# Prompt attention: two key heads of a block in one step, their matmuls alternating between the halves of the array

## The chip, the core and the metric

The kernel runs on one core of one Trainium2 chip. The metric is device time in microseconds. A core has TensorE (matmuls, a 128 x 128 array), VectorE, ScalarE, GpSimd and SyncE; each works through its own list of instructions in order and waits on semaphores for the others. In the profile they are PE (with PEld for weight loads), DVE, ACT, POOL and SP.

## What is computed

One inference step of a decoder trunk with two layers, for a prompt of 512 tokens and eight decode tokens. In each layer an input projection feeds four parallel mixers (a short convolution A, a wide convolution B, sliding-window attention C, a gated linear attention D), which are merged by gates, and a feed-forward part follows. The change touches the prompt's part of C. Cut to that, the reference is:

```python
# blocks of 128 queries; keys of this block and of the one before; 8 query heads in 2 key heads x 4
s = jnp.einsum('bnqkgd,bnskd->bnkgqs', qb, kb) * (HEAD_DIM ** -0.5)      # HEAD_DIM = 64
valid = (delta >= 0) & (delta < WINDOW) & (kpos[:, None, :] >= 0)        # WINDOW = 128
s = jnp.where(valid[None, :, None, None], s, NEG_INF)
m = jnp.maximum(jnp.max(s, axis=-1), sink)
p = jnp.exp(s - m[..., None])
denom = jnp.sum(p, axis=-1) + jnp.exp(sink - m)
p = (p / denom[..., None]).astype(v.dtype)
o = jnp.einsum('bnkgqs,bnskd->bnqkgd', p, vb)
```

## The kernel before

The layer's weights stream through TensorE as 103 weight slots (`SLOTS`). In each slot one output chunk of 128 channels for all 520 tokens is accumulated by `product` (line 604): three products of rounded and rest parts, two halves of 260 tokens, eight channel tiles, 48 matmuls; a branch slot has four tiles and 24 matmuls. There are two accumulators, so slot n waits until VectorE has taken slot n - 2 out of PSUM. For each weight tile ScalarE makes the rounded part (line 959) and VectorE the rest (line 1264), one or two slots ahead.

Everything else is hung between the slots by hand: `side(n)` is called on each engine for slot n. On TensorE it comes behind the matmuls of slot n; on VectorE and ScalarE it comes ahead of the weight tiles of later slots and of taking out slot n. The wide convolution's steps (`TAPS_AT`) follow on VectorE behind that. Slots 14 to 25 are the short convolution's (VectorE has about 4 to 6 us of it in slots 22 and 23), 26 to 29 and 34 to 37 are gates (48 matmuls), 30 to 33 and 38 to 41 are branches (24 matmuls), 42 to 50 the inputs of D. `S_AV` is slot 13. The decode tokens' attention runs before the prompt's, from slot 17 (`SATT`) on.

The prompt's attention is cut into eight groups g: four blocks of 128 queries times two key heads, each with four query heads. The list `ATT` gives the slot of each group's first step; here slots 20, 22, 24, 26, 32, 34, 37 and 41. With a = ATT[g]:

- `side(a)`: TensorE makes the scores (line 698), four matmuls with 64 active rows (the key head's channels, in rows 0 to 63 or 64 to 127), into PSUM banks 0 and 1. A matmul in plain f32 shows as two instructions.
- `side(a + 1)`: VectorE scales and masks (line 1258, `prob<-m,cs`), takes the maximum (line 1375) and joins it with the sinks; ScalarE makes the exponentials, one instruction per head with its sum (line 942).
- `side(a + 2)`: VectorE normalises (line 1255, `prob<-prob,small`); TensorE waits for that and transposes the probabilities (line 711) into banks 2 and 3.
- `side(a + 3)`: ScalarE copies them to SBUF; TensorE multiplies by the values (line 687), 64 active columns (rows 0 to 63 or 64 to 127 of the output), 512 moving columns, into bank 2.
- `side(a + 4)`: ScalarE copies the result into q's place.

The first block has 128 keys, the others 256. Groups overlap: TensorE's scores of the next group stand right behind the transposes of the one before, where the slots say so.

Of the kernel before, what the change touches and what calls it, by code (L numbers as in the profile page):

```python
# [27 lines left out]
ALU = mybir.AluOpType  # L28
# [3 lines left out]
P = 128  # L32
# [114 lines left out]
ATT = [S_AV + n for n in (7, 9, 11, 13, 19, 21, 24, 28)]  # L147
# [75 lines left out]
def build(nc, wt, xt, gm, par, cst, glam_d, scan_d, kc, vc, scst, ccst, gst,  # L223
          yt, o_sc, o_scs, o_cc, o_ccs, o_k, o_ks, o_v, o_vs, o_g, o_gs):
    ctx = ExitStack()
    with ctx:
# [28 lines left out]
        prob = place("prob", [P, GROUP, 2 * P], offset=base)  # L255
        probt = place("probt", [P, 2, GROUP * P], offset=base + 2 * SL)
# [47 lines left out]
        rmax, nmax, lsum, esink, rl = sm(0, 4), sm(4, 8), sm(8, 12), sm(12, 16), sm(16, 20)  # L304
        smax, slsum, sesink, srl, snmax = (sm(20 + i, 21 + i, NQ) for i in range(5))
# [40 lines left out]
        def sem(name):  # L346
# [75 lines left out]
            "a_s": "scores, in banks 0 and 1",  # L422
# [3 lines left out]
            "a_t": "... transposed, in banks 2 and 3",  # L426
            "a_tc": "... in SBUF",
            "a_o": "values, in bank 2",
# [140 lines left out]
        with nc.Fori(0, DEPTH) as layer:  # L569
            with nc.Block() as block:  # L570
# [28 lines left out]
                def _(pe):  # L599
# [22 lines left out]
                    def side(n):  # L622
# [56 lines left out]
                        for g in range(NBLK * NKV):  # L679
                            blk, kv = g // NKV, g % NKV  # L680
                            rows = slice(kv * HEAD, kv * HEAD + HEAD)
                            k0 = 0 if blk else 1
                            if n == ATT[g] + 3:

                                pe.wait_ge(s["a_tc"], g + 1)
# [4 lines left out]
                        for g in range(NBLK * NKV):  # L690
                            blk, kv = g // NKV, g % NKV
                            rows = slice(kv * HEAD, kv * HEAD + HEAD)
                            k0 = 0 if blk else 1
                            if n == ATT[g]:
# [7 lines left out]
                                ins.then_inc(s["a_s"], 1)  # L702
                            if n == ATT[g] + 2:
                                pe.wait_ge(s["a_p"], g + 1)
                                if g:
                                    pe.wait_ge(s["a_out"], g)
                                else:
                                    pe.wait_ge(s["s_out"], 2)
                                for kc in range(k0, 2):
                                    for h in range(GROUP):  # L710
                                        ins = nc.tensor.transpose(m4[:, 2 + kc, h * P:h * P + P],  # L711
                                                                  prob[:, h, kc * P:kc * P + P], ident)
                                ins.then_inc(s["a_t"], 1)

                        if n == G_VT:
                            pe.wait_ge(s["a_out"], 8)
# [221 lines left out]
                def _(a):  # L938
# [49 lines left out]
                    def side(n):  # L988
# [38 lines left out]
                        for g in range(NBLK * NKV):  # L1027
                            blk, kv = g // NKV, g % NKV
                            rows = slice(kv * HEAD, kv * HEAD + HEAD)
                            k0 = 0 if blk else 1  # L1030
                            if n == ATT[g] + 3:
                                a.wait_ge(s["a_t"], g + 1)
                                for kc_ in range(k0, 2):
                                    act(probt[:, kc_], m4[:, 2 + kc_], name="a_tc" if kc_ == 1 else None)
                            if n == ATT[g] + 4:
                                a.wait_ge(s["a_o"], g + 1)
                                act(q[rows, :, blk * P:blk * P + P],
                                    m4[rows, 2].rearrange("p (h n) -> p h n", h=GROUP), name="a_out")
                            if n == ATT[g] + 1:
                                a.wait_ge(s["a_max"], g + 1)  # L1040
                                for h in range(GROUP):
                                    act(prob[:, h, k0 * P:2 * P], prob[:, h, k0 * P:2 * P], ACT.Exp,
                                        bias=nmax[:, h:h + 1], accum_out=lsum[:, h:h + 1])
                                act(esink, esink, ACT.Exp, "a_exp")
                        c = n - (ATT[-1] + 5)
                        if 0 <= c < KB:
                            if c == 0:
                                st.need(("a_out", 8))
# [202 lines left out]
                def _(dve):  # L1251
# [49 lines left out]
                    def side(n):  # L1301
# [58 lines left out]
                        for g in range(NBLK * NKV):  # L1360
                            blk, kv = g // NKV, g % NKV
                            w = slice(0 if blk else P, 2 * P)
                            width = w.stop - w.start
                            if n == ATT[g] + 1:
                                dve.wait_ge(s["a_s"], g + 1)
                                if g:
                                    dve.wait_ge(s["a_t"], g)
# [3 lines left out]
                                for b in range(2):  # L1371
# [4 lines left out]
                                st.need(tt(rmax, rmax, par_("sink", kv * GROUP, GROUP), ALU.max))  # L1376
                                tt(esink, par_("sink", kv * GROUP, GROUP), rmax, ALU.subtract)
                                st(nc.vector.tensor_scalar(nmax, rmax, -1.0, None, ALU.mult), "a_max")
                            if n == ATT[g] + 2:
                                dve.wait_ge(s["a_exp"], g + 1)  # L1380
# [512 lines left out]
```

## Time and profile before

| | us |
|---|---|
| median of 3 runs | 2107.91 |
| lowest and highest run | 2107.56, 2107.99 |
| span of the profiled execution | 2105.4 |
| TensorE busy in it | 2055.8 |
| VectorE busy in it | 1225.6 |
| ScalarE busy in it | 787.3 |

The rows below come from one profiled execution. Times in a timeline are counted from its start. A matmul's shown duration reaches some 0.1 to 0.3 us past the start of the next one, since matmuls are pipelined; busy time of a group counts overlaps once. PEclk is the granted share of TensorE's clock: 1.00 is 2.4 GHz, 0.50 is 1.2 GHz. The attention of layer 0 lies at about 155 to 320 us, that of layer 1 at about 1200 to 1365 us.

### The profile page before, as it was taken

What the parts mean: (1) busy time and instruction counts of PE and PEld (TensorE: products, weight loads), DVE (VectorE), ACT (ScalarE), POOL (GpSimd) and SP (SyncE); (2) the same over time, 40 slices, a digit from 0 to 9 for tenths busy, and PEclk for the clock granted to TensorE, in tenths of its full rate; (3) what the DMA queues carried; (4) which work ended last, traced back from release to release, by engine and by line L of the source; (5) the groups of instructions that cost most, each with busy time, mean ns of one, the idle gap of its engine ahead of it and who ended that gap; (6) DMA issues with size and microseconds to landing.
All of it is one profiled execution on the core that took longest, in us unless ns stands there. A gap on an engine that the chain in (4) does not pass through costs nothing.

```text
span 2105.4 us, 38895 instructions
## 1 busy us (share of the span) xinstructions
PE 2055.8 (98%) x16516; PEld 1996.7 (95%) x16516; DVE 1225.6 (58%) x1667; ACT 787.3 (37%) x1209; POOL 379.8 (18%) x238
## 2 busy tenths in 40 slices
PE   6999999999999999999989999999999999999998
PEld 6999889998999999999989989899989999999998
DVE  4897667754555454354539875687445565433445
ACT  4313533543543332233233144336435433422332
POOL 0694000311103000000308930002111030000003
PEclk9999999999999999999999999999999999999999
DMA  7524413222222222222445242222223222222223
GB/s 234 96 88 77 81 61 111 81 74 94 108 101 81 100 92 89 100 80 77 138 120 92 83 63 79 90 82 81 93 81 121 81 101 84 91 90 95 100 75 125
DMA packets 70038, 199.54 MB, mean 95 GB/s; under 512 B 41554, under 2 KB 42706, under 8 KB 51408
## 3 DMA queue, kind: packets, MB, share of 16 engines
q1 hardware_dynamic: 26144, 177.50, 25.4%
q10 hardware_dynamic: 43760, 20.11, 5.4%
q8 instruction: 102, 1.67, 0.3%
q14 instruction: 32, 0.26, 0.0%
HBM read 187.42 MB, written 12.29 MB: 95 GB/s over the span
## 4 chain that ended last, share of the span: by engine, by line
PE 43%; DVE 5%; issue 1%; ACT 1%; POOL 0%; DVEq 0%; POOLq 0%
PE acc L604 40%; DVE cacc L1258 1%; DVE wlo L1264 1%; PE m L698 1%; PE m L687 1%; DVE q L1255 1%; PE m L781 0%; ACT tmp L942 0%; DVE sct L1258 0%; PE m L711 0%; PE m L773 0%; PE m L618 0%; DVE gt L1255 0%; PE m L808 0%; PE m L818 0%
## 5 line engine op out<-in xcount | busy, mean ns | idle before, releaser
L604 PE MATMUL acc<-xhi,wlo 128*128 128x260 f32 x3680 | 755.5, 287 | 29.0 <-PEq L567 19.6
L604 PE MATMUL acc<-xhi,whi 128*128 128x260 f32 x3680 | 744.4, 284 | 0.0
L604 PE MATMUL acc<-xlo,whi 128*128 128x260 f32 x3680 | 743.5, 284 | 0.0
L604 PEld LDWEIGHTS acc<-xhi,wlo 128*128 128x128 f32 x3680 | 572.6, 190 | 47.0 <-issue 40.6
L604 PEld LDWEIGHTS acc<-xhi,whi 128*128 128x128 f32 x3680 | 570.3, 189 | 0.0
L604 PEld LDWEIGHTS acc<-xlo,whi 128*128 128x128 f32 x3680 | 570.0, 190 | 0.0
L1264 DVE TENSOR_TENSOR wlo<-raw,whi 128x1024 fp32r<-128x1024 f32 (+3 forms) x344 | 433.4, 1268 | 37.3 <-ACT whi L959 35.9
L959 ACT ACTIVATE whi<-raw 128x1024 fp32r<-128x1024 f32 (+3 forms) x344 | 332.0, 994 | 259.1 <-PE acc L604 198.2
L942 ACT ACTIVATE gt<-gt 128x520 f32<-128x520 f32 x226 | 144.3, 638 | 218.8 <-DVE gt L1255 213.9
L1255 DVE TENSOR_TENSOR gt<-acc,rstd 128x520 f32<-128x520 f32 x80 | 55.9, 698 | 218.1 <-PE acc L604 194.0
L604 PE MATMUL acc<-hhi,whi 128*128 128x260 f32 x704 | 141.5, 282 | 0.0
L604 PE MATMUL acc<-hlo,whi 128*128 128x260 f32 x704 | 141.5, 282 | 0.0
L604 PE MATMUL acc<-hhi,wlo 128*128 128x260 f32 x704 | 141.4, 282 | 0.0
L1258 DVE SCALAR_TENSOR_TENSOR cacc<-cfu,pr,cacc 128x512 f32<-128x512 f32 x180 | 137.3, 789 | 1.6
L1718 POOL TENSOR_SCALAR ssum<-cfu,pr 128x512 f32<-128x512 f32 x60 | 119.5, 1991 | 5.9
L1762 POOL TENSOR_TENSOR tmp<-x 128x520 f32<-128x520 f32 x2 | 2.1, 1053 | 656.0 <-DVE x L1681 656.0
L1649 DVE TENSOR_TENSOR gt<-acc,rstd 128x520 f32<-128x520 f32 x44 | 30.8, 700 | 134.0 <-PE acc L604 122.9
L604 PEld LDWEIGHTS acc<-hlo,whi 128*128 128x128 f32 x704 | 108.4, 188 | 0.0
L604 PEld LDWEIGHTS acc<-hhi,wlo 128*128 128x128 f32 x704 | 108.4, 188 | 0.0
L604 PEld LDWEIGHTS acc<-hhi,whi 128*128 128x128 f32 x704 | 108.3, 188 | 0.0
L604 PE MATMUL acc<-ohi,wlo 128*128 128x260 f32 x512 | 107.3, 291 | 0.5 <-DVE gt L1255 0.5
L604 PE MATMUL acc<-ohi,whi 128*128 128x260 f32 x512 | 103.4, 284 | 0.0
(224 smaller groups left out, 2167.2 us busy)
## 6 DMA issues: line engine op xcount, KB each, us to landing
raw<-in_wt SPq DMA_DIRECT2D x142, 1024.0 KB, 4.9
raw<-in_wt SPq DMA_DIRECT2D x16, 768.0 KB, 4.3
raw<-in_wt SPq DMA_DIRECT2D x16, 640.0 KB, 3.8
x<-yt ACTq DMA_DIRECT2D x2, 2080.0 KB, 9.5
yt<-x ACTq DMA_DIRECT2D x16, 260.0 KB, 2.1
x<-in_xt SPq DMA_DIRECT2D x4, 520.0 KB, 5.2
yt<-in_xt SPq DMA_DIRECT2D x1, 2080.0 KB, 16.2
s<-in_gs ACTq DMA_DIRECT2D x4, 512.0 KB, 3.5
```

Source lines behind the costliest of these rows:

```text
L604: ins = nc.tensor.matmul(out[:, h], a, b[:, h * TH:h * TH + TH], start=first and n == 0, stop=last and n == 2)
L687: ins = nc.tensor.matmul(m4[rows, 2], vb[:, blk - 1 + kc, rows], probt[:, kc], start=kc == k0, stop=kc == 1)
L698: ins = nc.tensor.matmul(m4[:, h // 2, (h % 2) * 256 + k0 * P:(h % 2) * 256 + 256], q[rows, h, blk * P:blk * P + P], kt[rows, (blk - 1 + k ...
L942: return st(nc.scalar.activation(out, in_, func, **kw), name)
L959: nc.scalar.activation(whi[:, ts, 0:length], raw[:, e, off:off + length], ACT.Copy)\
L1255: return st(nc.vector.tensor_tensor(out, in0, in1, op), name)
L1258: return st(nc.vector.scalar_tensor_tensor(out=out, in0=in0, scalar=scalar, in1=in1, op0=op0, op1=op1), name)
L1264: nc.vector.tensor_tensor(wlo[:, ts, 0:length], raw[:, e, off:off + length], whi[:, ts, 0:length].bitcast(F32), ALU.subtract)\
L1649: nc.vector.tensor_tensor(halves(t), acc_of(0), halves(rstd[:]), ALU.mult)\
L1718: st(nc.gpsimd.tensor_scalar(ssum[:, 0:SEQ], cfu[:, c, w:w + SEQ], par_("cc", c * W2 + w), None, ALU.mult))
L1762: nc.gpsimd.tensor_tensor(tmp[:, 0], x[:, 0], x[:, 0], ALU.mult).then_inc(s["ss_sq"], 1)
```

## The change

The eight groups become four steps, one for each block of 128 queries, with both key heads. The first steps stand in slots 22, 27, 32 and 37. In the scores the loop over the two key heads is inside the loop over four query heads, so that the instruction list goes from rows 0 to 63 to rows 64 to 127 and back; the scores fill all four banks, banks 0 and 1 for the first key head, 2 and 3 for the second. In the values the key head is inside the loop over key chunks, so that the list goes from columns 0 to 63 to 64 to 127 and back, both into bank 0. The softmax handles eight heads at once, and the buffers for the probabilities double; the transposed probabilities lie where the decode tokens' buffers were, so ScalarE now waits, ahead of its first copy, until the new caches have been written out (`kv_out`). The scores of a block wait until the result of the block before is out of PSUM. Branch C's rounded parts and the load of the first GLA states come four slots earlier, from slot 42 on.

```diff
-ATT = [S_AV + n for n in (7, 9, 11, 13, 19, 21, 24, 28)]
+ATT = [S_AV + n for n in (9, 14, 19, 24)]
...
-        prob = place("prob", [P, GROUP, 2 * P], offset=base)
-        probt = place("probt", [P, 2, GROUP * P], offset=base + 2 * SL)
+        prob = place("prob", [P, NKV * GROUP, 2 * P], offset=base)
+        probt = place("probt", [P, 2, NKV, GROUP * P], offset=base + 4 * SL)
...
+                            if n == ATT[blk] + 3:
+                                pe.wait_ge(s["a_tc"], blk + 1)
                                 for kc in range(k0, 2):
-                                    ins = nc.tensor.matmul(m4[rows, 2], vb[:, blk - 1 + kc, rows], probt[:, kc],
-                                                           start=kc == k0, stop=kc == 1)
+                                    for kv in range(NKV):
+                                        rows = slice(kv * HEAD, kv * HEAD + HEAD)
+                                        ins = nc.tensor.matmul(m4[rows, 0], vb[:, blk - 1 + kc, rows], probt[:, kc, kv],
+                                                               start=kc == k0, stop=kc == 1)
...
-                                if g:
-                                    pe.wait_ge(s["a_max"], g)
-                                for h in range(GROUP):
-                                    ins = nc.tensor.matmul(
-                                        m4[:, h // 2, (h % 2) * 256 + k0 * P:(h % 2) * 256 + 256],
-                                        q[rows, h, blk * P:blk * P + P],
-                                        kt[rows, (blk - 1 + k0) * P:(blk + 1) * P], start=True, stop=True)
+                                if blk:
+                                    pe.wait_ge(s["a_out"], blk)
+                                for h in range(GROUP):
+                                    for kv in range(NKV):
+                                        rows = slice(kv * HEAD, kv * HEAD + HEAD)
+                                        ins = nc.tensor.matmul(
+                                            m4[:, 2 * kv + h // 2, (h % 2) * 256 + k0 * P:(h % 2) * 256 + 256],
+                                            q[rows, h, blk * P:blk * P + P],
+                                            kt[rows, (blk - 1 + k0) * P:(blk + 1) * P], start=True, stop=True)
...
+                            if n == ATT[blk] + 2:
+                                pe.wait_ge(s["a_p"], blk + 1)
                                 for kc in range(k0, 2):
-                                    for h in range(GROUP):
-                                        ins = nc.tensor.transpose(m4[:, 2 + kc, h * P:h * P + P],
-                                                                  prob[:, h, kc * P:kc * P + P], ident)
+                                    for kv in range(NKV):
+                                        for h in range(GROUP):
+                                            ins = nc.tensor.transpose(m4[:, 2 * kc + kv, h * P:h * P + P],
+                                                                      prob[:, kv * GROUP + h, kc * P:kc * P + P], ident)
...
+                            if n == ATT[blk] + 3:
+                                if blk == 0:
+                                    a.wait_ge(s["kv_out"], 64)
+                                a.wait_ge(s["a_t"], blk + 1)
                                 for kc_ in range(k0, 2):
-                                    act(probt[:, kc_], m4[:, 2 + kc_], name="a_tc" if kc_ == 1 else None)
+                                    for kv in range(NKV):
+                                        act(probt[:, kc_, kv], m4[:, 2 * kc_ + kv],
+                                            name="a_tc" if kc_ == 1 and kv else None)
...
-                                for h in range(GROUP):
+                                for h in range(NKV * GROUP):
                                     act(prob[:, h, k0 * P:2 * P], prob[:, h, k0 * P:2 * P], ACT.Exp,
                                         bias=nmax[:, h:h + 1], accum_out=lsum[:, h:h + 1])
...
-                                for b in range(2):
+                                for b in range(4):
                                     sc_ = m4[:, b].rearrange("p (h n) -> p h n", h=2)[:, :, w]
                                     r = stt(prob[:, 2 * b:2 * b + 2, w], sc_, HEAD ** -0.5, mask, ALU.mult, ALU.add)
                                 st.need(r)
                                 st.need(st(nc.vector.reduce_max(rmax, prob[:, :, w], AX)))
...
-                                tt(prob[:, :, w], prob[:, :, w], rl.unsqueeze(2).broadcast_to([P, GROUP, width]),
+                                tt(prob[:, :, w], prob[:, :, w], rl.unsqueeze(2).broadcast_to([P, heads, width]),
                                    ALU.mult, "a_p")
```

## Rows read from the trace of the kernel before

**Rows 1.** The page: span, and TensorE's busy time, share and instructions.

```profile
span 2105.4 us, 38895 instructions
...
PE 2055.8 (98%) x16516; PEld 1996.7 (95%) x16516; DVE 1225.6 (58%) x1667; ACT 787.3 (37%) x1209; POOL 379.8 (18%) x238
```

**Rows 2.** TensorE's groups by line: busy us, mean ns, idle before, releasers.

```profile
L698 PE MATMUL m<-kt,q 64*128 64x256 f32 (+1 forms) x128 | 28.7, 365 | 0.0
L687 PE MATMUL m<-probt,vb 128*64 128x512 f32 x56 | 27.5, 607 | 0.0
...
L711 PE MATMUL m<-cs,prob 128*128 128x128 f32 x112 | 15.2, 274 | 3.4 <-DVE prob L1255 2.8 <-issue 0.6
```

**Rows 3.** Timelines of TensorE, single groups: start, us, engine, line, operation, count.

```profile
177.16 1.16 PE L698 MATMUL m<-kt,q 64*128 64x128 f32 x8
...
436.36 0.72 PE L793 MATMUL m<-gq,gk 64*128 64x128 f32 x8
...
215.66 1.93 PE L687 MATMUL m<-probt,vb 128*64 128x512 f32 x4
...
500.87 1.94 PE L808 MATMUL m<-vbd,tmp 8*64 8x512 f32 x8
```

**Rows 4.** Windows, one weight slot each: stretch, us, engines' busy time, PEclk, DMA.

```profile
217.52:223.35 5.83, 5.83 (x49) 5.83 (x49) 3.31 (x5) 2.40 (x4) 0.00 (x0) 1.00 1.12 46
194.01:199.96 5.95, 5.95 (x50) 5.81 (x49) 4.65 (x8) 2.74 (x9) 0.00 (x0) 1.00 0.02 4
242.67:245.66 2.99, 2.99 (x26) 2.99 (x26) 2.77 (x6) 0.00 (x0) 0.00 (x0) 1.00 0.00 0
```

**Rows 5.** Timeline, slots 38 and 39 of layer 0: softmax of the seventh group.

```profile
278.58 1.29 DVE L1258 SCALAR_TENSOR_TENSOR prob<-m,cs 128x512 f32<-128x512 f32 x2 [1.76 <-PE m L698]
...
279.90 1.22 DVE L1375 TENSOR_REDUCE small<-prob 128x4 f32<-128x1024 f32 x1
...
281.63 0.51 ACT L942 ACTIVATE prob<-prob,small 128x256 f32<-128x256 f32 x1 [3.51 <-DVE small L1378]
...
283.71 1.04 ACT L959 ACTIVATE whi<-raw 128x1024 fp32r<-128x1024 f32 x1
...
284.32 1.23 DVE L1255 TENSOR_TENSOR prob<-prob,small 128x1024 f32<-128x1024 f32 x1
...
285.60 1.09 PE L711 MATMUL m<-cs,prob 128*128 128x128 f32 x8 [1.10 <-DVE prob L1255]
```

**Rows 6.** TensorE's waits in the whole span: total us, times, longest us.

```profile
PE m L663 <- DVE qz L1335: 7.2, 2, 3.6
PE m L711 <- DVE prob L1255: 2.8, 4, 1.1
```

**Rows 7.** Timeline of VectorE in slots 22 to 24 of layer 0.

```profile
176.83 0.70 DVE L1255 TENSOR_TENSOR tmp<-acc,rstd 128x520 f32<-128x520 f32 x1
...
182.78 0.76 DVE L1258 SCALAR_TENSOR_TENSOR prob<-m,cs 128x256 f32<-128x256 f32 x2
183.57 0.69 DVE L1375 TENSOR_REDUCE small<-prob 128x4 f32<-128x512 f32 x1
...
186.29 0.69 DVE L1255 TENSOR_TENSOR tmp<-acc,rstd 128x520 f32<-128x520 f32 x1
...
190.75 0.69 DVE L1255 TENSOR_TENSOR prob<-prob,small 128x512 f32<-128x512 f32 x1
```

**Rows 8.** Windows of the stretches around stalls, and two of 96 weight matmuls.

```profile
139.30:142.70 3.40, 3.40 (x17) 3.07 (x15) 3.33 (x5) 0.00 (x0) 3.22 (x3) 0.50 0.27 43
...
1182.00:1187.20 5.20, 5.18 (x23) 4.85 (x24) 5.09 (x8) 0.00 (x0) 4.93 (x4) 0.50 0.48 161
...
285.00:286.50 1.50, 0.90 (x9) 0.90 (x9) 1.50 (x3) 0.00 (x0) 0.00 (x0) 1.00 1.01 426
...
163.74:176.63 12.89, 12.89 (x97) 12.89 (x97) 8.40 (x14) 3.76 (x11) 12.16 (x9) 0.89 0.23 81
296.35:308.00 11.65, 11.65 (x97) 11.65 (x97) 9.34 (x15) 4.07 (x11) 0.00 (x0) 1.00 0.01 3
```

More of the change, by code:

```diff
@@ L303, in sm @@
             return small[0:rows, a:b]
-        rmax, nmax, lsum, esink, rl = sm(0, 4), sm(4, 8), sm(8, 12), sm(12, 16), sm(16, 20)
-        smax, slsum, sesink, srl, snmax = (sm(20 + i, 21 + i, NQ) for i in range(5))
+        rmax, nmax, lsum, esink, rl = (sm(8 * i, 8 * i + 8) for i in range(5))
+        smax, slsum, sesink, srl, snmax = (sm(84 + i, 85 + i, NQ) for i in range(5))
         gdec = [sm(52 + 8 * p, 60 + 8 * p) for p in range(2)]
@@ L420, in build @@
             "s_out": "... in q's place",
-            "a_s": "scores, in banks 0 and 1",
+            "a_s": "scores of a block, all heads, in all banks",
             "a_max": "masked scores in SBUF, and their negated maximum",
@@ L425, in build @@
             "a_p": "probabilities",
-            "a_t": "... transposed, in banks 2 and 3",
+            "a_t": "... transposed, in all banks",
             "a_tc": "... in SBUF",
-            "a_o": "values, in bank 2",
+            "a_o": "values, in bank 0",
             "a_out": "... in q's place",
@@ L678, in side @@
                             ins.then_inc(s["s_pv"], 1)
-                        for g in range(NBLK * NKV):
-                            blk, kv = g // NKV, g % NKV
-                            rows = slice(kv * HEAD, kv * HEAD + HEAD)
+                        for blk in range(NBLK):
                             k0 = 0 if blk else 1
-                            if n == ATT[g] + 3:
-                                pe.wait_ge(s["a_tc"], g + 1)
+                            if n == ATT[blk] + 3:
+                                pe.wait_ge(s["a_tc"], blk + 1)
@@ L689, in side @@
                                 ins.then_inc(s["a_o"], 1)
[L690 to L694, printed above, removed]
-                                if g:
-                                    pe.wait_ge(s["a_max"], g)
-                                for h in range(GROUP):
-                                    ins = nc.tensor.matmul(
-                                        m4[:, h // 2, (h % 2) * 256 + k0 * P:(h % 2) * 256 + 256],
-                                        q[rows, h, blk * P:blk * P + P],
-                                        kt[rows, (blk - 1 + k0) * P:(blk + 1) * P], start=True, stop=True)
[L702 to L706, printed above, removed]
+                            if n == ATT[blk]:
+                                if blk:
+                                    pe.wait_ge(s["a_out"], blk)
@@ L713, in side @@
                                 ins.then_inc(s["a_t"], 1)
                         if n == G_VT:
[L716 removed]
+                            pe.wait_ge(s["a_out"], NBLK)
                             for b in range(NBLK):
@@ L1047, in side @@
                             if c == 0:
-                                st.need(("a_out", 8))
+                                st.need(("a_out", NBLK))
                                 a.wait_ge(s["s_out"], 2)
@@ L1359, in side @@
                                 st(nc.vector.tensor_copy(q[r, :, SEQ:T], o[:, kv]), "s_out")
-                        for g in range(NBLK * NKV):
-                            blk, kv = g // NKV, g % NKV
+                        for blk in range(NBLK):
                             w = slice(0 if blk else P, 2 * P)
                             width = w.stop - w.start
[L1364 to L1367, printed above, removed]
+                            heads = NKV * GROUP
+                            if n == ATT[blk] + 1:
+                                dve.wait_ge(s["a_s"], blk + 1)
+                                if blk:
+                                    dve.wait_ge(s["a_t"], blk)
                                 else:
@@ L1375, in side @@
                                 st.need(st(nc.vector.reduce_max(rmax, prob[:, :, w], AX)))
[L1376 to L1377 removed]
+                                st.need(tt(rmax, rmax, par_("sink", 0, heads), ALU.max))
+                                tt(esink, par_("sink", 0, heads), rmax, ALU.subtract)
                                 st(nc.vector.tensor_scalar(nmax, rmax, -1.0, None, ALU.mult), "a_max")
[L1379 to L1380 removed]
+                            if n == ATT[blk] + 2:
+                                dve.wait_ge(s["a_exp"], blk + 1)
                                 st.need(tt(lsum, lsum, esink, ALU.add))
                                 st.need(st(nc.vector.reciprocal(rl, lsum)))
[L1383 removed]
+                                tt(prob[:, :, w], prob[:, :, w], rl.unsqueeze(2).broadcast_to([P, heads, width]),
                                    ALU.mult, "a_p")
```

19 lines of the change are left out of this document (8 added, 11 removed).

## The prediction

> **What bounds the kernel now.** I read the page first: the execution lasts 2105.4 us and TensorE is busy for 2055.8 us of it [rows 1]. So time is won only where TensorE works less, and lost wherever it stands still. The views of TensorE's own groups come next: the prompt's scores keep it busy for 28.7 us, the value matmuls for 27.5 us, the transposes of the probabilities for 15.2 us, and 3.4 us of standing still lie directly before those transposes, nearly all of it behind VectorE's normalisation of the probabilities [rows 2]. These are the sums over both layers: 2 x 8 groups (four blocks, two key heads). The view of waits says the same of the transposes, four waits of at most 1.1 us, and names another wait that the change doesn't touch, 3.6 us for the decode tokens' query in each layer; it is used below as a measure [rows 6].
>
> So there are two questions. What do 28.7 + 27.5 us of half-filled array cost when the halves take turns? And is VectorE's and ScalarE's softmax for twice as many heads still done before TensorE asks for it?
>
> **What the alternation gives.** Scores use 64 rows of the array, values 64 of its columns. Before, all matmuls of a group sit on the same half. Eight instructions of scores with 128 keys take 1.16 us; eight of another stage, whose list goes from one row half to the other, take 0.72 us at the same shape [rows 3]. The display starts them in pairs: of 1.16 us some 0.28 is a fixed end, so 0.88 against 0.44, a half. For column halves, four value instructions of 512 columns take 1.93 us, and eight of 512 columns in the decode tokens' state update, spread over both column halves, take 1.94 us [rows 3]: twice the work in the same time. That row has 8 active array rows where the values have 128, so it is the nearest row and not the thing itself. I take a half for both: 28.7/2 + 27.5/2 = 28.1 us gained. The bounds: nothing gained on the values (13.75 us less) if 128 rows behave otherwise; and 1.16/0.72 = 1.6 in place of 2, which gives 56.2 x (1 - 1/1.6) = 21 us, if the fixed part comes back in every group.
>
> The Trainium skill (TensorE: Matmul & The Clock Gate, "Measured speedup vs the span model") reports 2.38 times for three column tiles and 3.07 for four row tiles, some 0.79 of the full factor; by that estimate two halves give 1.6 and the gain is 21 us. The rows above show both: 1.6 with the fixed end of a short group, 2.0 in the long one.
>
> Smaller terms. A weight slot of 48 matmuls takes 5.95 us behind a scores group and 5.83 us behind values [rows 4]; scores and transposes stand before twelve such slots per layer now and before eight afterwards, so 8 x 0.12 = 1.0 us over both layers. The 3.4 us before the transposes go, since those waits are replaced by the new ones that are counted next. Sum of gains: 28.1 + 3.4 + 1.0 = 32.5 us.
>
> **What the softmax of eight heads costs in delay.** VectorE masks, takes the maximum and hands over; ScalarE makes one exponential per head; VectorE normalises; only then can TensorE transpose, two slots after the scores. Now TensorE has two slots of other work in between. The seventh group of layer 0 shows the chain of four heads with 256 keys [rows 5]: two maskings 278.58 to 279.90, 1.32 us; maximum 1.22; ScalarE from 281.63 to 283.71, 2.08 us; normalisation 1.23; TensorE starts at 285.60 after standing for 1.10 us.
>
> With eight heads, counted from E, the end of the block's own weight slot: the scores take 1.95 us (as long as one group now, by the halving) and VectorE starts 0.1 later, at E + 2.05. Masking is four operations in place of two, 2.55 us (0.61 each and 0.1 for the last one's end). The maximum over 2048 elements: the rows for 512 and 1024 elements are 0.69 and 1.22 [rows 5, 7], 0.53 per 512, so 2.28. The small operations and the hand-over take 0.5 as now (the maximum ends at 281.12, the first exponential starts at 281.63). The exponentials start at E + 7.4 and take 8 x 0.495 + 0.1 = 4.1: E + 11.5. Sum and reciprocal 0.4, normalisation over 2048 elements 2.3 (0.69 for 512, 1.23 for 1024) [rows 5, 7]: probabilities at E + 14.3 with a hand-over of 0.1.
>
> TensorE meanwhile has its scores (1.95) and the next two slots; a slot of a gate has 48 matmuls and takes 5.83 to 5.95 us, one of a branch 24 and takes 2.99 [rows 4]. That gives, per layer:
> - block 1 (slot 27, next two slots both gates): 1.95 + 5.95 + 5.83 = 13.7, so it stands for 0.6 us
> - block 2 (32, then a branch and a gate): 1.95 + 2.99 + 5.83 = 10.8, so 3.5 us
> - block 3 (37, then two branches): 1.95 + 2.99 + 2.99 = 7.9; VectorE enters 0.1 later after its convolution steps, so 6.5 us
> - block 0 (22) has 128 keys, so half the width, but VectorE is in the short convolution there. From its start on slot 22 to the end of a normalisation for four heads it works without a break from 176.83 to 191.44 (190.75 + 0.69), 14.6 us [rows 7]. Eight heads add two maskings (0.7), 0.53 for the maximum and 0.54 for the normalisation: 16.4. TensorE has 1.1 + 5.95 + 5.83 less some 0.2 by which VectorE starts behind the end of the slot, an estimate: 12.7. It stands for 3.7 us.
>
> Together 14.3 per layer, 28.6 us for two. Nothing on TensorE hides them: all its instructions stand in one queue behind the wait. Behind it VectorE and ScalarE catch up, so nothing of theirs comes late afterwards. The copies after the transposes (four of about 0.5 us on ScalarE) reach the value matmuls of block 1 within 0.2 us of need, behind a branch slot; left at nothing, up to 0.5 us in all. The added wait of ScalarE for the new caches' DMA stands in slot 25, seven slots after these DMAs are issued in slot 18, with only weight conversions queued behind it; at nothing. The load of the first GLA states and branch C's rounding come four slots earlier; both have slots to spare, at nothing.
>
> **What the standing does to the clock.** A stall of 3.6 us for the decode tokens' query comes before the row at 139.30 and before the one at 1182.00; after them TensorE works 3.40 us and 5.18 us at 0.50 of its clock, the lower level of 1.2 GHz; around the stall of 1.10 us (row at 285.00) the clock is 1.00 [rows 6, 8]. The price: 96 matmuls take 12.89 us at a mean clock of 0.89 against 11.65 at full [rows 8]; 0.11 lost at half speed is 2.84 us at half, so 0.44 us per us, 1.5 and 2.3 us for the two stalls, 1.9 on average. Six of the new stalls are 3.5 us or longer: 11.4 us. The bounds are 0 and, for all eight, 2.3 each, 18.4. The same row at 163.74 is a slow stretch behind the decode tokens' sixteen tiny value matmuls and the first scores group; that neighbour moves two slots away, so it may vanish (3 us in two layers) or not; I take half, 1.5.
>
> **Sum.** -32.5 + 28.6 + 11.4 - 1.5 = +6.0 us on the profiled execution of 2105.4, whose span the median of 2107.91 exceeds by 2.5 us that the change doesn't touch: 2107.9 + 6.0, so 2113.9 us, 0.28% slower. The matmul time falls by what it should, and TensorE gives it back by standing.
>
> **Rivals.**
> - Faster: the clock stays up. The stalls come as counted, but no slow stretch follows, and the one behind the decode tokens goes: -32.5 + 28.6 - 3 = -6.9, 2101.0 us. For it: the 1.10 us stall left the clock alone. Against: both 3.6 us stalls brought it down. It decides below a clock cost of 0.9 us per long stall. 0.12.
> - No change: only the two stalls of 6.5 us cost clock, 2 x 2.3 = 4.6, and the stretch behind the decode tokens stays: -32.5 + 28.6 + 4.6 = +0.7, 2108.6 us. For it: 3.5 and 3.7 lie close to the one measured length, and the hand count of a stall is good to perhaps 0.5 us. 0.20.
> - The halves overlap by 1.6 only: the gain is 21 and not 28.1, 2121.0 us. For it the short row of 0.72; against it the long one of 1.94. The Trainium skill's page named above comes to this by its own figures. 0.10.
> - The clock stays low for longer, since transposes and not weight slots follow a stall: eight times 2.3, and nothing back behind the decode tokens: -32.5 + 28.6 + 18.4 = +14.5, 2122.4 us. 0.10.
> - That the change doesn't alternate at all is excluded: the loop over the heads is inside the loop over queries and over key chunks.
>
> **How the numbers follow.** The forecast has 0.48; its own spread, from the clock's two prices and half a us per stall, is 2109 to 2119. The least that a measurement can tell from no change here is about 0.2%, 4.2 us: below 2103.7 is faster, above 2112.1 slower. Faster 0.12. Same: the second rival and 0.10 of the forecast's lower end, 0.30. Slower: 0.38 of the forecast and the two dear rivals, 0.58. The range from 2102 to 2122 leaves out most of the faster rival and of the dearest one.
>
> **What would show it.** Right: scores near 14.4 and values near 13.8 us of busy time; four waits per layer before the transposes of about 3.7, 0.6, 3.5 and 6.5 us, named by VectorE's write of the probabilities; the stretches behind the long ones at 0.50. Wrong: values still at 27 us (column halves don't overlap with 128 rows); waits before the transposes under 10 us a layer (a row of four heads doesn't scale as I did); a granted clock of 1.00 right behind the stalls.

## The result: slower by 0.36%

| | before | after |
|---|---|---|
| median of 7 runs each, same chip | 2106.25 us | 2113.46 us |
| lowest and highest run | 2100.95, 2107.99 | 2110.85, 2114.1 |
| time of the profiled execution | 2107.91 us | 2114.1 us |
| its span | 2105.4 us | 2112.3 us |
| TensorE busy in it | 2055.8 us | 2035.2 us |

The ratio of the times is 1.0036, with a 95% interval of 1.0026 to 1.0045. The kernel is 7.2 us slower by the medians; the prediction had 6.0 us.

The page of the kernel after, its span and its busy times, answers to [rows 1]:

```profile
span 2112.3 us, 38801 instructions
...
PE 2035.2 (96%) x16516; PEld 1991.2 (94%) x16516; DVE 1219.3 (58%) x1611; ACT 780.8 (37%) x1193; POOL 381.3 (18%) x238
```

TensorE works 20.6 us less with the same 16516 instructions, and yet the span is 6.9 us longer: it stands 27.5 us longer. Where both come from is in its groups by line (busy us, mean ns, then idle time before them and what ended it), which answer to [rows 2]:

```profile
L708 PE MATMUL m<-cs,prob 128*128 128x128 f32 x112 | 21.6, 370 | 28.9 <-DVE prob L1254 28.9
L698 PE MATMUL m<-kt,q 64*128 64x256 f32 (+1 forms) x128 | 14.3, 363 | 0.0
L687 PE MATMUL m<-probt,vb 128*64 128x512 f32 x56 | 13.8, 607 | 0.0
```

Scores (L698) and values (L687) are halved, from 28.7 and 27.5 us, with as many instructions of the same mean length: they now run two at a time. The transposes (L708) are preceded by 28.9 us of standing in place of 3.4, all of it ended by VectorE's normalised probabilities. The transposes themselves take longer too, 21.6 us in place of 15.2, though nothing of them was changed; that is the clock, as the next rows show.

The waits of TensorE after (total us, times, longest), which answer to [rows 6]. The wait for the decode tokens' query, the measure from which the clock was priced, is as long as it was:

```profile
PE m L708 <- DVE prob L1254: 28.9, 8, 6.4
...
PE m L663 <- DVE qz L1334: 7.2, 2, 3.6
```

But what follows it is not as it was. In layer 1 the same stall of 3.59 us was followed by a clock of 0.50 before (the row at 1182.00 in [rows 8]) and is followed by 1.00 now, as the start of the query's matmuls and the window from there show:

```profile
1186.23 1.96 PE L663 MATMUL m<-kts,qz 128*64 128x128 f32 x16 [3.59 <-DVE qz L1334]
```

```profile
1186.23:1190.00 3.77, 3.77 (x32) 3.60 (x33) 3.70 (x5) 0.00 (x0) 3.59 (x3) 1.00 0.30 56
```

The softmax of block 3 in layer 0, from the timeline (start, us, engine, line, operation, in brackets the idle time before it), answers to [rows 5]. The block's own weight slot ends at 277.37, where its scores begin:

```profile
277.37 2.00 PE L698 MATMUL m<-kt,q 64*128 64x256 f32 x16
...
279.41 2.48 DVE L1257 SCALAR_TENSOR_TENSOR prob<-m,cs 128x512 f32<-128x512 f32 x4
...
281.93 2.29 DVE L1374 TENSOR_REDUCE small<-prob 128x8 f32<-128x2048 f32 x1
...
284.73 0.51 ACT L939 ACTIVATE prob<-prob,small 128x256 f32<-128x256 f32 x1 [4.55 <-DVE small L1377]
...
288.78 1.04 ACT L956 ACTIVATE whi<-raw 128x1024 fp32r<-128x1024 f32 x1
...
289.35 2.29 DVE L1254 TENSOR_TENSOR prob<-prob,small 128x2048 f32<-128x2048 f32 x1
...
291.69 3.68 PE L708 MATMUL m<-cs,prob 128*128 128x128 f32 x16 [6.39 <-DVE prob L1254]
295.02 0.78 PE L604 MATMUL acc<-ohi,wlo 128*128 128x260 f32 x2
...
298.90 1.94 PE L687 MATMUL m<-probt,vb 128*64 128x512 f32 x8
```

Read it from the top: scores for 2.00 us, masking 2.48, maximum 2.29, eight exponentials from 284.73 to 288.78, normalisation 2.29, and TensorE starts its transposes at 291.69, which is 14.32 us after 277.37. It has stood for 6.39 us by then. The transposes then take 3.33 us (291.69 to 295.02), and the weight slot of 24 matmuls behind them 3.88 us (295.02 to 298.90), where such a slot took 2.99 before [rows 4].

The windows of the kernel after (stretch, us, busy time of PE, PEld, DVE, ACT and POOL with their instructions, granted clock, DMA). The first two lie behind the stalls of blocks 2 and 3, the third is the transposes of block 1, the last is the stretch behind the decode tokens' value matmuls, the one at 163.74 in [rows 8]:

```profile
252.49:259.32 6.83, 6.00 (x28) 6.01 (x29) 4.97 (x6) 4.21 (x8) 0.00 (x0) 0.50 0.13 19
290.04:296.87 6.83, 5.17 (x24) 5.18 (x25) 4.00 (x4) 1.46 (x4) 0.00 (x0) 0.50 0.01 2
226.39:228.11 1.72, 1.72 (x16) 1.72 (x17) 1.72 (x3) 1.10 (x2) 0.00 (x0) 1.00 0.24 95
162.44:174.15 11.71, 11.71 (x98) 11.57 (x97) 7.27 (x9) 1.07 (x1) 11.16 (x7) 1.00 0.27 90
```

The first two windows begin inside the stalls, 0.8 and 1.7 us before their ends; from there the clock is 0.50 for 6.83 us, so 16 transposes take 3.33 us there; behind block 1's stall of 0.61 us it is 1.00 and sixteen take 1.72. Behind the decode tokens 96 weight matmuls take 11.71 us at a clock of 1.00, where they took 12.89 at 0.89: the slow stretch is gone.

The 20.6 us less of work are 14.4 and 13.7 saved on scores and values and 2.6 behind the decode tokens (12.89 less 11.71 in layer 0, 13.13 less 11.71 in layer 1), against 6.4 more for the transposes and 4.8 more for the six weight slots behind long stalls (34.6 us in place of 4 x 5.93 and 2 x 3.05); the remaining 1.1 us is a net of several terms. The largest are 2.4 us less for the decode tokens' query matmuls and the 96 weight matmuls behind them in layer 1, where the clock stayed up, and 1.6 us more for one stretch at a clock of 0.50 in the part of layer 1 where D's matmuls run. The kernel before has two such stretches there, this one has three, and no stall comes before them:

```profile
1512.00:1515.40 3.40, 3.40 (x17) 3.40 (x17) 1.84 (x2) 1.99 (x4) 0.00 (x0) 0.50 0.01 2
```

The 27.5 us more of standing are 28.9 - 3.4 before the transposes, and 1.9 at the decode tokens' own transposes, in this one execution (2.1 us in place of 0.2; in the runs below that wait is 0.4 to 0.6). These 1.9 us are the other side of the 2.4: TensorE comes earlier to a wait that ends when VectorE is done.

### The profile page after: what moved, and what is told of

It is laid out like the page before. It is cut to its first block and busy times, and to the rows that moved or that the text cites. A ratio compares the mean times of both kernels' runs of the same rounds, so it can differ in the third digit from the quotient of the medians.

```text
span 2112.3 us, 38801 instructions
## 1 busy us (share of the span) xinstructions
PE 2035.2 (96%) x16516; PEld 1991.2 (94%) x16516; DVE 1219.3 (58%) x1611; ACT 780.8 (37%) x1193; POOL 381.3 (18%) x238
```

## Experiments

The theory: alternating halves the attention matmuls; the loss is VectorE's and ScalarE's softmax for eight heads, which no longer fits into two slots, and the slow clock that follows when TensorE stands. Six kernels, each made from the kernel after, test the parts of it. The ratios are to the kernel before, run on the same chip in the same session (medians 2105.99 us for the first four, 2108.0 for the last two).

### Is it the alternation? Both heads in one step, but one half after the other

The values come first in the code, the scores second:

```diff
-                                for kc in range(k0, 2):
-                                    for kv in range(NKV):
+                                for kv in range(NKV):
+                                    for kc in range(k0, 2):
                                         rows = slice(kv * HEAD, kv * HEAD + HEAD)
                                         ins = nc.tensor.matmul(m4[rows, 0], vb[:, blk - 1 + kc, rows], probt[:, kc, kv],
                                                                start=kc == k0, stop=kc == 1)
...
-                                for h in range(GROUP):
-                                    for kv in range(NKV):
+                                for kv in range(NKV):
+                                    for h in range(GROUP):
                                         rows = slice(kv * HEAD, kv * HEAD + HEAD)
                                         ins = nc.tensor.matmul(
```

> Both loops swapped: the matmuls of the first key head all come before those of the second, in scores (eight instructions per half) and values (four per half; two in the first block). Nothing else differs from the changed kernel. Theory (the order in the list is what lets the halves work at once): scores back to about 28.7 us and values to about 27.5 us of busy time, 28 us in all, less about 2 us since TensorE comes later to the wait of block 0; about 2139 us. Rival (TensorE takes instructions for the other half from further down its list, so having both heads in one step is enough): values stay at 13.8 us, scores between 14.4 and 28.7, and the time between 2113 and 2128 us.

Measured: 2120.64 us, ratio 1.0065 (1.0048 to 1.0082), 7.2 us above the kernel after. The groups by line, columns as above:

```profile
L698 PE MATMUL m<-kt,q 64*128 64x256 f32 (+1 forms) x128 | 21.2, 363 | 0.0
...
L687 PE MATMUL m<-probt,vb 128*64 128x512 f32 x56 | 13.8, 607 | 0.0
```

The rival came out. The values stay at 13.8 us whatever the order, and the scores lie halfway between 14.3 and 28.7. They are 6.9 of the 7.2 us. That the rest nearly cancels in the profiled executions is chance: the waits before the transposes and the transposes take 2.2 us less (27.7 and 20.6), and three stretches at a clock of 0.50 where D's matmuls run in layer 0, of which the kernel after has none there, take 4.6 us more. Why halfway is seen in one group: sixteen instructions, eight for each half. Here is its row in the timeline, and three windows of 0.70 us in it, counting the score instructions alone; then two such windows of the group at 277.37 in the kernel after:

```profile
277.91 2.96 PE L698 MATMUL m<-kt,q 64*128 64x256 f32 x16
```

```profile
278.00:278.70 0.70, 0.70 (x4) 0.61 (x5) 1.00 0.00 0
279.00:279.70 0.70, 0.70 (x9) 0.67 (x8) 1.00 0.00 0
280.00:280.70 0.70, 0.70 (x5) 0.41 (x3) 1.00 0.00 0
```

```profile
277.50:278.20 0.70, 0.70 (x8) 0.63 (x10) 1.00 0.00 0
278.20:278.90 0.70, 0.70 (x10) 0.63 (x8) 1.00 0.00 0
```

One half alone shows 4 or 5 instructions in 0.70 us, two halves show 8 to 10. The starts of the single instructions in the trace agree: the first five lie 0.22 to 0.32 us apart, a sixth starts 0.01 us behind the fifth, six more by 279.63 about 0.11 apart, and the last four 0.22 apart. So with eight of one half ahead of eight of the other, four run alone, then four run beside the second half's first four, then that half's last four run alone: twelve steps in place of eight, 2.96 us in place of 2.00. TensorE takes up instructions for the free half from further down its list, but only about four down. The Trainium skill (TensorE: Matmul & The Clock Gate, "The mechanism") says that matmuls start strictly in the order of the list; these rows speak against that for two halves of the array. What makes the halves overlap is therefore that both heads stand in one step. The strict alternation is worth about 7 us, all of it in the scores.

### Is the slow clock caused by the standing? Useless matmuls in the stalls

```diff
+HOLD = (30, 0, 26, 40)
...
                             if n == ATT[blk] + 2:
+                                pe.wait_ge(s["acc_out"], n)
+                                for i in range(HOLD[blk]):
+                                    nc.tensor.matmul(acc[:, (n + 1) % 2, 0, 0:248], whi[:, TILE_OF[n][0][0] % 4, 0:P],
+                                                     xhi[:, 0, 0:248], start=True, stop=True)
                                 pe.wait_ge(s["a_p"], blk + 1)
```

The matmuls fill most of the stalls of blocks 0, 2 and 3; their results are overwritten unused.

> The changed kernel with 30, 26 and 40 weight matmuls without use (248 columns) ahead of the wait for the probabilities in blocks 0, 2 and 3, into the accumulator of the next slot, once VectorE has emptied it. They fill about 3.5, 3.0 and 4.6 us of the stalls of 3.9, 3.5 and 6.4 us, so the time at which the probabilities arrive is the same, and TensorE hardly stands. Theory (the slow transposes and slots behind the stalls are the clock that falls because TensorE stood): granted clock near 1.00 there, transposes from 21.6 to about 13 us, slots back to 5.9 and 3.0, about 13 us in all; about 2100 us. Rival (transposes and slots behind a wait are slow for another reason, or the dummies delay TensorE as much as they save): 2112 us or more.

Measured: 2105.39 us, ratio 0.9991 (0.998 to 1.0002), 8 us less than the kernel after, with 192 matmuls more. The groups by line, and the windows of two filled stalls (blocks 0 and 3 of layer 0):

```profile
L707 PE MATMUL acc<-xhi,whi 128*128 128x248 f32 x192 | 23.1, 277 | 2.4 <-DVE mg L1259 2.4
L713 PE MATMUL m<-cs,prob 128*128 128x128 f32 x112 | 14.4, 277 | 6.1 <-DVE prob L1259 4.2 <-issue 1.9
```

```profile
186.59:191.50 4.91, 4.45 (x40) 4.26 (x39) 4.74 (x10) 2.12 (x5) 0.00 (x0) 1.00 0.44 185
282.50:289.50 7.00, 6.55 (x57) 6.35 (x57) 5.11 (x7) 3.39 (x12) 0.00 (x0) 1.00 0.42 150
```

The clock is 1.00 in both windows, and the transposes are back from 21.6 to 14.4 us. The weight slots behind the stalls are too, as the windows of the slots behind blocks 0 and 3 show, first in the kernel after and then in this one:

```profile
192.54:199.33 6.79, 6.79 (x51) 6.65 (x49) 2.65 (x4) 2.56 (x4) 0.00 (x0) 0.86 0.31 104
...
295.02:298.90 3.88, 3.88 (x26) 3.74 (x24) 0.00 (x0) 3.01 (x5) 0.00 (x0) 0.76 0.00 0
```

```profile
191.50:197.43 5.93, 5.93 (x51) 5.79 (x50) 3.38 (x5) 2.56 (x4) 0.00 (x0) 1.00 0.15 25
...
289.48:292.54 3.06, 3.06 (x28) 2.92 (x26) 0.63 (x1) 2.78 (x5) 0.00 (x0) 1.00 0.02 5
```

So the standing itself brought the clock down, and working through it keeps the clock up. The full 12 to 13 us of the clock don't come back, since the filling overshoots: the useless matmuls and the waits that are left, 23.1 + 2.4 + 6.1 = 31.6 us, replace 28.9 us of standing and so cost 2.7.

### Are the stalls worth what they last? The later steps one slot later

```diff
+LATE = [1, 1, 1, 2]
...
-                            if n == ATT[blk] + 2:
+                            if n == ATT[blk] + LATE[blk] + 2:
                                 pe.wait_ge(s["a_p"], blk + 1)
...
-                            if n == ATT[blk] + 2:
+                            if n == ATT[blk] + 2 + (blk == NBLK - 1):
...
-                        c = n - (ATT[-1] + 5)
+                        c = n - (ATT[-1] + 7)
```

The first edit is that of the transposes; ScalarE's copies and the values (+ 3) and the results (+ 4) get the same LATE. The second is VectorE's normalisation, later for block 3 alone, the third branch C's rounded parts.

> The changed kernel with the transposes, copies, values and results one slot later for blocks 0 to 2 and two slots later for block 3, whose normalisation on VectorE is also one slot later; branch C's rounding two slots later. Theory (the stalls are the softmax of eight heads, 14.3 us after the block's slot, against two slots of other work, and the slow clock follows from them): with a third slot TensorE has 16.6 to 19 us of other work, for block 3 about 13.9 with three branch slots; the waits before the transposes go from 28.9 to under 2 us, the transposes from 21.6 to about 13 us, the slots behind them lose about 5 us of slow clock; about 2072 us, and faster than the kernel before by the 32 us that the prediction counted as gains. Rival (the wait only moves: to the scores of the next block, to the copies, or to the slots that VectorE takes out late): over 2095 us.

Measured: 2081.47 us, ratio 0.988 (0.9863 to 0.9896), 32.0 us less than the kernel after. The groups by line:

```profile
L688 PE MATMUL m<-probt,vb 128*64 128x512 f32 x56 | 14.0, 616 | 1.2 <-ACT probt L940 1.2
L709 PE MATMUL m<-cs,prob 128*128 128x128 f32 x112 | 13.5, 272 | 0.0
```

No wait is left before the transposes, and they take 13.5 us: 8.1 of the 21.6 us in the kernel after were the clock. The direction was right and the amount 9 us short of the expectation. What came instead is in the waits of this kernel, in the timeline of slot 31 of layer 0, with the window behind that row, and in the timeline of block 3's softmax:

```profile
PE acc L605 <- issue: 12.2, 3, 9.6
...
PE acc L605 <- DVE mg L1255: 2.4, 2, 1.2
```

```profile
227.25 0.28 PE L605 MATMUL acc<-ohi,wlo 128*128 128x260 f32 x1 [1.94 <-issue]
```

```profile
227.00:232.00 5.00, 4.75 (x25) 4.17 (x26) 0.52 (x1) 1.24 (x2) 0.00 (x0) 0.66 0.31 128
```

```profile
272.93 2.29 DVE L1375 TENSOR_REDUCE small<-prob 128x8 f32<-128x2048 f32 x1
...
276.74 0.69 DVE L1255 TENSOR_TENSOR mg<-acc,gt 128x520 f32<-128x520 f32 x1
...
280.35 2.29 DVE L1255 TENSOR_TENSOR prob<-prob,small 128x2048 f32<-128x2048 f32 x1
```

```profile
277.49 0.51 PE L605 MATMUL acc<-ohi,wlo 128*128 128x260 f32 x2 [1.19 <-DVE mg L1255]
```

VectorE takes a branch slot's result out of PSUM 1.2 us late in each layer (mg at 276.74). What stands in its way is the masking and the maximum of block 3's eight heads; the normalisation, at 280.35, comes only behind it. ScalarE's copies are 0.6 us late in each layer (probt); and at the branch slots' beginning TensorE stands for 1.94 us in layer 0 and 0.70 in layer 1 on nothing that the profile names (the "issue" row has 9.5 us in the kernel after). Behind the 1.94 us the clock is at 0.50 for part of the 5 us shown, 0.66 in the mean. These account for some 6 us of waits and 1.7 of clock. In the profiled execution there are, besides, two stretches of 3.4 us at 0.50 in each layer where D's matmuls run (the kernel after: none and three), 1.5 us more in sum. The cause of the unnamed wait isn't shown; the last section says what the trace suggests.

### The same with block 3's normalisation at its old place

The edit against the kernel just shown:

```diff
-                            if n == ATT[blk] + 2 + (blk == NBLK - 1):
+                            if n == ATT[blk] + 2:
```

> As the run with later transposes, but VectorE's normalisation of block 3 stays two slots behind the scores. Theory (VectorE's list is in order, so while it waits there for the exponentials, at E + 11.5 us, and normalises until E + 14.3, it doesn't take out slot 39; TensorE ends slot 40 at about E + 10.9 and needs that accumulator for slot 41): a wait of about 4 us per layer at a weight slot, plus 2 us of clock, so 8 to 12 us above the run with later transposes, about 2082 us. Rival (VectorE is off the path, its place doesn't matter): the same time as that run.

Measured: 2087.55 us, ratio 0.9915 (0.9898 to 0.9931), 6.1 us above the kernel above. The wait for VectorE, in the waits of this kernel:

```profile
PE acc L605 <- DVE mg L1255: 7.7, 4, 2.7
```

It grows from 2.4 to 7.7 us, which is 5.3 of the 6.1: the two waits of 1.2 us stay, and one of 2.7 us comes in each layer. A VectorE step that waits for the exponentials holds up what is queued behind it on VectorE, here the taking out of a branch slot's result, and TensorE stands for its accumulator: the wait isn't removed by moving TensorE's own step alone. The expected cost was higher, 8 to 12 us: a wait of 4 us per layer came as 2.7, and a slow clock followed in one layer only. In layer 0 the clock is 1.00 behind the 2.7 us, in layer 1 it is 0.50 for 3.4 us from 1318.2 on.

### One number: block 3 in slot 41, where two long slots follow

```diff
-ATT = [S_AV + n for n in (9, 14, 19, 24)]
+ATT = [S_AV + n for n in (9, 14, 19, 28)]
```

> One number differs from the changed kernel: block 3 starts in slot 41 and not 37, so that two slots of 48 matmuls and not two branch slots follow its scores. Theory (the stall is 14.3 us less the work that follows): its stall goes from 6.4 to 0.6 us, like block 1's, and the slow clock behind it goes, 2 us; 2 x 7.8 us less, about 2098 us, faster than the kernel before. Rival (the last block stalls for what VectorE does there, convolution steps and, from slot 42 on, three of them per slot): its stall stays above 3 us, 2105 us or more.

Measured: 2094.07 us, ratio 0.9935 (0.9919 to 0.9952). The start of block 3's transposes in layer 0, and the group over both layers:

```profile
302.20 1.97 PE L708 MATMUL m<-cs,prob 128*128 128x128 f32 x16 [0.61 <-DVE prob L1254]
```

```profile
L708 PE MATMUL m<-cs,prob 128*128 128x128 f32 x112 | 19.2, 340 | 17.3 <-DVE prob L1254 17.3
```

The stall of 6.39 us becomes 0.61, just as block 1's with the same two long slots behind it, and its transposes are at full speed (1.97 shown). The waits fall by 11.6 us and the time by 19.4 against the kernel after. Of the surplus 2.4 us are in the transposes (21.6 to 19.2) and 1.6 in the decode tokens' wait; 2.8 is not in the profile at all, since the profiled execution is the slowest of the four and its span is 16.6 us shorter, not 19.4; the rest was not traced to rows. This one number makes the change a gain of 0.65% in place of a loss.

### All of it: transposes three slots behind the scores, four for block 0, and block 3 in slot 41

```diff
+ATT = [S_AV + n for n in (8, 14, 19, 28)]
+LATE = [2, 1, 1, 1]
...
+                        c = n - (ATT[-1] + 6)
```

with the normalisation two slots behind the scores everywhere, and transposes, copies, values and results later by LATE as above.

> The steps in slots 21, 27, 32 and 41, transposes three slots behind the scores (four for block 0), the normalisation two slots behind everywhere; branch C's rounding from slot 47. Block 3 then has three slots of 48 matmuls behind its scores in place of three branch slots, block 0 one slot more for ScalarE's copies. Theory (what was left in the run with later transposes were two places: values of block 0 behind ScalarE's copies, 0.6 us, and a branch slot of block 3 behind VectorE's taking out of slot 38, 1.2 us): both go, 3.6 us for two layers, about 2077 us where that run had 2081.5. Rival (what is left lies elsewhere, in the waits for nothing that the profile shows): 2081 us.

Measured: 2075.22 us (2074.2 to 2076.32), ratio 0.9848 (0.9832 to 0.9865): 1.5% faster than the kernel before. Its page's line, and its groups by line:

```profile
span 2072.9 us, 38803 instructions
...
PE 2023.4 (98%) x16516; PEld 1980.3 (96%) x16516; DVE 1221.3 (59%) x1611; ACT 780.3 (38%) x1193; POOL 380.3 (18%) x238
```

```profile
L699 PE MATMUL m<-kt,q 64*128 64x256 f32 (+1 forms) x128 | 14.3, 363 | 0.0
L688 PE MATMUL m<-probt,vb 128*64 128x512 f32 x56 | 13.8, 607 | 0.0
L709 PE MATMUL m<-cs,prob 128*128 128x128 f32 x112 | 13.5, 272 | 0.0
```

No row of the prompt's attention is waited for any more, and TensorE works 32.4 us less than before. The time is 32.8 us less than before in the same session; the prediction had counted 32.5 us of gains. That these agree so closely is luck in part. Of the 32.5 the 3.4 us of waits came back in other places (2.5 us at a branch slot that the profile doesn't name, 0.6 for VectorE at a weight slot, 0.3 at the decode tokens' transposes); in return the transposes, in half as many groups, take 13.5 us where they took 15.2, and the slow stretch behind the decode tokens is gone. The change was worth what the prediction counted, and the schedule took it.

## Why the prediction was right, step by step

- **The halving** was right in size: 14.3 and 13.8 us against 14.35 and 13.75. The estimate worked out from the Trainium skill's figures (TensorE: Matmul & The Clock Gate, "Measured speedup vs the span model"), 1.6 times for two halves, doesn't hold here: 28.7/14.3 = 2.0 and 27.5/13.8 = 2.0. The prediction's reason was only half right. It put the overlap down to the order of the list; the run with the halves one after the other shows that the values need no alternation and that the scores get half their gain without it.
- **The chain of eight heads** was right in its sum, 14.32 against 14.3 us, by its scaling with the number of elements: masking 2.48 (2.55), maximum 2.29 (2.28), exponentials 4.05 (4.1), normalisation 2.29 (2.3).
- **The stalls** were right: 3.93, 0.61, 3.52 and 6.39 us in layer 0 and within 0.02 of that in layer 1, against 3.7, 0.6, 3.5 and 6.5; 28.9 in all against 28.6. Counting what TensorE has to do in the two slots after the scores, and subtracting it from the chain, was enough. Block 0 is 0.2 off, where VectorE's start was an estimate.
- **The clock** was right for the six long stalls of the softmax and a little low in its size: 8.1 us in the transposes and 4.8 in the weight slots behind them, 12.9, against six times 1.9 = 11.4. The prediction's 0.44 us per us came from weight matmuls; per long stall it is 2.15 us. The rival in which the clock stays up would have given 2101; the run with useless matmuls shows that the standing is the cause behind these stalls. But the row from which the price was taken didn't repeat: the decode tokens' stall of 3.59 us in layer 1, followed by 0.50 before, is followed by 1.00 after. It is the only one of sixteen such stalls, two in each of the eight profiled executions, that left the clock up.
- **Behind the decode tokens** the prediction took half of 3 us, and the whole came, about 2.8: 2.6 in the weight slots and 0.2 in the scores group that had stood in the slow stretch. Why it went isn't shown by an experiment; in every kernel made from the kernel after it is gone.
- **Waits put at nothing** (the copies, the caches' DMA, branch C's rounding) show no wait of TensorE in the kernel after. Late copies and late branch slots appear only in the experiments.

The two profiled executions sum up as follows: work -28.1 for scores and values, +6.4 for the transposes, +4.8 for the slots behind the stalls, -2.6 behind the decode tokens and -1.1 for the rest; standing +27.5. That is +6.9 us, the difference of their spans; the medians differ by 7.2. (The forecast time, 2113.9 us, lies within 0.5 of the measured median by luck: with more runs the median before fell from 2107.9 to 2106.25.) Misses on both sides nearly cancel. The clock cost 1.5 us more than predicted, the stretch behind the decode tokens gave 1.3 us more, and three terms were not in the prediction: 1.7 us less for transposes in half as many groups (15.2 against 13.5 us where the clock stays up), 0.5 us less at the decode tokens' query (-2.4 and +1.9), 1.6 us more for a slow stretch in D.

The slow stretches in D deserve a warning. In the eight profiled executions the clock is at 0.50 for none to 10.2 us per layer where D's matmuls run, with no stall of TensorE right before, and what decides on it was not traced. Each 3.4 us of it cost about 1.5 us, so single executions of two kernels can differ by some microseconds through this alone.

In the experiments the weakest expectation was that of the kernel with later steps, 2072 for 2081.5: the theory counted all of the stalls and the clock as recoverable and had no term for the next wait on VectorE and ScalarE.

## What to carry to other kernels

When heads are merged to fill the array, recompute the latency of the step between the two matmul stages: it grows with the heads while TensorE's cover shrinks, so the distance between scores and transposes has to grow with it, by slots that are long enough. Count a stall of TensorE at more than its length: here 29 us of standing cost 13 us more by the slow clock. And look for the one late step whose place is wrong; moving block 3 by four slots turned the loss into a gain.

## What the runs showed of the hardware

- TensorE takes up matmuls for the idle half of its array from about four instructions further down its list. That is read from the scores, which lie in row halves: eight per half overlap wholly only when they alternate (14.3 against 21.2 us). The values, in column halves with at most four per half, overlap wholly in either order (13.8 us), which fits; more than four per half were not tried there.
- A transpose follows the granted clock like other matmuls: sixteen of them take 1.72 us at 1.00 and 3.33 us at 0.50.
- The length of a stall alone doesn't decide on the clock. In the kernel after the six stalls of 3.5 to 6.4 us before the transposes were each followed by 0.50, those of 0.61 us never; of the two stalls of 3.59 us before the decode tokens' query the one in layer 0 was, the one in layer 1 not. Shorter ones went both ways too: 2.7 us in the kernel with the normalisation at its old place (1.00 in layer 0, 0.50 in layer 1), and 1.94 us in the kernel with later steps (0.66 in the mean of 5 us); in the last kernel a stall of 2.10 us at the same place left it at 1.00, as its timeline and the window from that row show:

```profile
227.75 0.29 PE L605 MATMUL acc<-ohi,wlo 128*128 128x260 f32 x1 [2.10 <-issue]
```

```profile
227.00:232.00 5.00, 4.25 (x31) 3.19 (x30) 1.80 (x4) 1.70 (x3) 0.00 (x0) 1.00 0.62 213
```

- What ends these two stalls, no row names. The DMA packets in the trace suggest that instructions came late. In the queue that the page calls instruction, 16 KB come about every 16 us, but here 31.8 and 32.0 us passed, the late packet started when the stall began (225.07 for 225.31, 225.48 for 225.65), and TensorE went on 1.2 and 1.3 us after it had landed. At the two shorter stalls in layer 1 of these kernels it went on 1.5 us after such a packet. The kernel after has 28.1 us between two packets there and no such stall, but there TensorE had stood before the transposes. No experiment tests this, and why the packets were late is open.
